# First round of a trunk kernel rewritten: order of the loads, split of the casts, place of a small fp32 product, and the gate as one product

### What does this kernel compute?

```
h    = rms_norm(x, norm_g);  proj = h @ w_in            # 1024 -> 3584: q f i z_a | u v z_b
forget = lb + (1 - lb) * sigmoid(f);  k = 1 - forget
o_a  = hgrn2(silu(q), log(forget), k, i, state)          # recurrence, 4 heads of 128, returns the state too
o_a  = rms_norm(o_a, hgrn_norm_g) * silu(z_a)            # the gate
v_n  = layer_norm(gelu(v), ln_g, ln_b)
o_b  = gelu(u) * (w_causal @ v_n + b_s) * silu(z_b)      # w_s: per head 128 x 128, causal within a chunk
y    = rms_norm(x + concat(o_a, o_b) @ w_out, final_norm_g)
```

### What does the change do?

- The order of the loads: the weights of the first seven groups go ahead of most constants. The identity in bf16 rides in the parameter tile, and `reset` is written by POOL instead of being loaded.
- The first tiles: the second tile's normed rows have a buffer of their own (`xn1`, which lies in `kk`), the squares go to `szb`, and PE forms F of the first two tiles before it turns the sample tile.
- The casts: of each eight chunks ACT takes three and DVE five, where each took four.
- `prepare` moves from behind Q of round 0 to behind F of round 1, and its bias row is added by one product of 512 columns for each bank, where there were four of 128.
- The gate: `hgrn_norm_g` is folded into w_out as it is cast, and mixA is one product of 512 columns, where it was four of 128.
- The sample tile's scores are four products of 128x128, where they were eight smaller ones.
- The order of the calls is new on all engines, in round 0 and 1 above all, and in some places of the later rounds. On ACT F of round 1 now stands ahead of the cast of the first sample state.

```diff
--- before.py
+++ after.py
...
-        idb = sb("idb", [128, 128], BF16)
...
-        par = sb("par_sb", [128, 40])
+        par = sb("par_sb", [128, 104])
+        idb = par[:, 40:104].bitcast(BF16)
...
-        bsrow = gv[0][0:1, :]
-        bsrowS = gv[1][0:1, :]
+        xn1 = f2(kk[:])
+        bsrow = C_P[0:1, :]
+        bsrowS = C_S[0:1, :]
-        smask = Sst[:, 0:256]
+        smask = t1[0][:].bitcast(F32)
...
+        ACT_CHUNKS = ((2,), (4, 6))
+        DVE_CHUNKS = ((0, 1, 3), (5, 7))
+        ACT_ALL, DVE_ALL = 27, 45
+        def cast_of(k):
+            gi, c = divmod(k, 8)
+            mine = ACT_CHUNKS[0] + ACT_CHUNKS[1]
+            if c in mine:
+                return a_cast, 3 * gi + mine.index(c) + 1
+            mine = DVE_CHUNKS[0] + DVE_CHUNKS[1]
+            return v_cast, 5 * gi + mine.index(c) + 1
...
                 for bk, W32, row, done in ((SC, WcT32, bsrow, t_cP), (OB, WbdT32, bsrowS, t_cS)):
+                    take(bk)
+                    e.matmul(banks[bk][:], ones1[:], row, start=True, stop=False)
                     for h in range(4):
-                        o = banks[bk][:, hs(h)]
-                        e.matmul(o, b_bc[:, hs(h)], W32[:, hs(h)], start=True, stop=False)
-                        mm = e.matmul(o, ones1[:], row[:, hs(h)], start=False, stop=True)
+                        mm = e.matmul(banks[bk][:, hs(h)], b_bc[:, hs(h)], W32[:, hs(h)], start=False, stop=(h == 3))
...
                 for c in range(8):
-                    mm = e.transpose(pb[:, hs(c)], xn[:, hs(c)], idb[:])
+                    mm = e.transpose(pb[:, hs(c)], (xn1 if xo(i) == 1 else xn)[:, hs(c)], idb[:])
...
                 w.wait_ge(g_QS, 1)
                 w.wait_ge(g_KS, 1)
-                scores_of(KtS, QtS, 0, t_scS)
+                for h in range(4):
+                    mm = e.matmul(banks[SC][:, hs(h)], KtS[:, h, :], QtS[:, h, :], start=True, stop=True)
+                mm.then_inc(t_scS, 1)
...
-            xT(0), xT(1), xT(SI), F(0, 0), F(0, 1), FS(), Q(0, 0), QS(), prepare(), ZA(0, 0), Q(0, 1), ZA(0, 1), ZAS(), ZBS(), ZB(0, 0), ZB(0, 1)
-            US(), U(0, 0), scores_sample(), U(0, 1), V(0), V(1), V(SI), I(0), xT(2), scores(0), I(1), I(SI), xT(3), F(1, 0), F(1, 1), scores(1)
-            o_u(0), state(1, 0), ZA(1, 0), mix(0), Q(1, 0), Q(1, 1), state(1, 1), onT(0), o_u(1), mix(1), ZA(1, 1), ZB(1, 0), out(0, 0), out(0, 1)
-            ZB(1, 1), onT(1), state(1, 2), xT(4), U(1, 0), U(1, 1), state(1, 3), out(1, 0), V(2), out(1, 1), V(3), xT(5), I(2), I(3)
+            xT(0), xT(1), F(0, 0), xT(SI), F(0, 1), FS(), QS(), Q(0, 0), Q(0, 1), ZA(0, 0), ZA(0, 1), ZAS(), ZBS(), ZB(0, 0), US(), ZB(0, 1)
+            U(0, 0), scores_sample(), U(0, 1), V(0), V(1), V(SI), I(0), scores(0), xT(2), I(1), I(SI), xT(3), F(1, 0), F(1, 1), prepare(), o_u(0)
+            scores(1), state(1, 0), ZA(1, 0), Q(1, 0), onT(0), state(1, 1), mix(0), Q(1, 1), o_u(1), ZA(1, 1), mix(1), out(0, 0), ZB(1, 0), ZB(1, 1)
+            out(0, 1), state(1, 2), xT(4), onT(1), U(1, 0), U(1, 1), state(1, 3), V(2), out(1, 0), V(3), out(1, 1), xT(5), I(2), I(3)
             for r in range(2, NR - 1):
                 (a, b), (c, d), (n0, n1), s = TILES[r - 1], TILES[r], following(r), SI if r == SQ else None
-                o_turn(r), mix(s), F(r, 0), scores(a), F(r, 1), scores(b), o_u(a), state(r, 0), ZA(r, 0), onT(s), Q(r, 0), out(s, 0), out(s, 1)
-                Q(r, 1), mix(a), state(r, 1), onT(a), o_u(b), ZA(r, 1), ZB(r, 0), mix(b), out(a, 0), out(a, 1), ZB(r, 1), state(r, 2), onT(b)
-                U(r, 0), xT(n0), U(r, 1), state(r, 3), out(b, 0), V(c), V(d), out(b, 1), I(c), xT(n1), I(d)
...
+                        gain = ghn[:, c:c + 1] if c < 4 else 1.0
+                        e.activation(w_out_sb[:, c, 512 * hf:512 * hf + 512], wst[k % NSLOT], AF.Copy, scale=gain).then_inc(a_cast, 1)
...
-                w.wait_ge(t_xT, x)
-                e.activation(xn[:], xin[x % 2][:], AF.Square, accum_out=ssx[x % 2][:]).then_inc(a_xsq, 1)
+                if x in (1, 2):
+                    w.wait_ge(a_xsq, x)
+                    w.wait_ge(g_xn, x - 1)
+                elif x >= 3:
+                    w.wait_ge(t_xT, x)
+                e.activation(f2(szb[:]) if x < 3 else xn[:], xin[x % 2][:], AF.Square, accum_out=ssx[x % 2][:]).then_inc(a_xsq, 1)
...
-            xsq(0), bounds(), cast(0, 0), xsq(1), xsq(SI), cast(0, 1), cast(1, 0), F(0, 0), F(0, 1), cast(1, 1), FS(), ln(0), lnS(), cast(2, 0)
-            QS(), cast(2, 1), Q(0, 0), cast(3, 0), spatial_bias(), cast(3, 1), Q(0, 1), ZA(0, 0), cast(4, 0), ZA(0, 1), expsS(), exps(0), ZAS()
-            cast(4, 1), ZB(0, 0), ZBS(), cast(5, 0), cast(5, 1), ZB(0, 1), U(0, 0), US(), U(0, 1), cast(6, 0), gvv(0), gvv(1), cast(6, 1), vh(0)
-            gvv(SI), xsq(2), cast(7, 0), vh(1), vh(SI), xsq(3), cast(7, 1), cast(8, 0), cast(8, 1), s0c(1, 0), s0c(1, 1), F(1, 0), F(1, 1), oq(1, 0)
-            osq(0), ln(1), ZA(1, 0), xsq(4), Q(1, 0), Q(1, 1), s0c(1, 2), oq(1, 1), s0c(1, 3), osq(1), ZB(1, 0), ZA(1, 1), exps(1), ZB(1, 1), fsq(0)
-            oq(1, 2), U(1, 0), oq(1, 3), U(1, 1), fsc(0), xsq(5), gvv(2), gvv(3), vh(2), vh(3)
+            xsq(0), cast(0, 0), bounds(), xsq(1), cast(0, 1), xsq(SI), cast(1, 0), F(0, 0), F(0, 1), cast(1, 1), FS(), cast(2, 0), ln(0), cast(2, 1)
+            cast(3, 0), lnS(), QS(), cast(3, 1), Q(0, 0), Q(0, 1), ZA(0, 0), ZA(0, 1), cast(4, 0), exps(0), expsS(), cast(4, 1), ZBS(), ZAS()
+            cast(5, 0), ZB(0, 0), ZB(0, 1), cast(5, 1), US(), U(0, 0), U(0, 1), xsq(2), cast(6, 0), gvv(0), cast(6, 1), gvv(1), vh(0), gvv(SI)
+            cast(7, 0), vh(1), xsq(3), cast(7, 1), cast(8, 0), vh(SI), F(1, 0), cast(8, 1), F(1, 1), xsq(4), s0c(1, 0), spatial_bias(), ln(1)
+            s0c(1, 1), osq(0), oq(1, 0), ZA(1, 0), oq(1, 1), s0c(1, 2), Q(1, 0), Q(1, 1), osq(1), ZA(1, 1), exps(1), ZB(1, 0), ZB(1, 1), oq(1, 2)
+            s0c(1, 3), fsq(0), xsq(5), U(1, 0), U(1, 1), gvv(2), oq(1, 3), vh(2), gvv(3), fsc(0), vh(3)
...
-                for h in range(4):
-                    z = szaS[:, h, :] if i == SI else sza[i // 2 % 2][:, h, 128 * (i % 2):128 * (i % 2) + 128]
-                    op = e.scalar_tensor_tensor(mixT[y % 2][:, h, :], onT_ps[:, hs(h)], ghn[:, h:h + 1], z, ALU.mult, ALU.mult)
-                op.then_inc(v_mixA, 1)
+                z = szaS[:] if i == SI else sza[i // 2 % 2][:, :, 128 * (i % 2):128 * (i % 2) + 128]
+                e.tensor_tensor(mixT[y % 2][:, 0:4, :], onT_ps.rearrange("v (h t) -> v h t", h=4), z, ALU.mult).then_inc(v_mixA, 1)
...
-            bounds(), cast(0, 0), xT(0), cast(0, 1), xT(1), xT(SI), cast(1, 0), cast(1, 1), kks(0), kksS(), spatial(), scan(0), cast(2, 0)
-            cast(2, 1), E(0), cast(3, 0), cast(3, 1), scanS(), cast(4, 0), cast(4, 1), cast(5, 0), cast(5, 1), scS(), cast(6, 0), bn(0), vr(0)
-            bn(1), vr(1), bn(SI), cast(6, 1), vr(SI), cast(7, 0), dcs(), I(0), vout(SI), cast(7, 1), cast(8, 0), xT(2), xT(3), cast(8, 1), I(1)
-            I(SI), khm(1, 0), sc(0), spb(0), sc(1), khm(1, 1), kks(1), rs(0), snew(1, 0), upd(0), onn(0), spb(1), t1f(0), khm(1, 2), mixA(0)
-            snew(1, 1), scan(1), khm(1, 3), E(1), rs(1), t1f(1), onn(1), add(0, 0), add(0, 1), mixA(1), rf(0), snew(1, 2), xT(4), snew(1, 3)
-            add(1, 0), upd(1), add(1, 1), bn(2), bn(3), xT(5), I(2), vr(2), vr(3), I(3)
+            cast(0, 0), xT(0), bound_logits(), cast(0, 1), xT(1), cast(1, 0), bounds(), xT(SI), cast(1, 1), kks(0), kksS(), cast(2, 0), cast(2, 1)
+            cast(3, 0), scan(0), cast(3, 1), scanS(), E(0), cast(4, 0), dcs(), cast(4, 1), cast(5, 0), spb(0), cast(5, 1), cast(6, 0), cast(6, 1)
+            bn(0), scS(), vr(0), bn(1), spatial(), vr(1), khm(1, 0), bn(SI), cast(7, 0), vr(SI), xT(2), sc(0), I(0), cast(7, 1), xT(3), I(1)
+            cast(8, 0), cast(8, 1), khm(1, 1), kks(1), vout(SI), I(SI), sc(1), scan(1), rs(0), snew(1, 0), onn(0), upd(0), spb(1), t1f(0), khm(1, 2)
+            mixA(0), E(1), rs(1), snew(1, 1), t1f(1), onn(1), upd(1), add(0, 0), add(0, 1), snew(1, 2), rf(0), khm(1, 3), mixA(1), xT(4), snew(1, 3)
+            bn(2), add(1, 0), vr(2), xT(5), add(1, 1), bn(3), I(2), vr(3), I(3)
...
+            def resets():
+                e.memset(reset[:], 1.0).then_inc(g_reset, 1)
+                w.wait_ge(g_reset, 1)
+                e.memset(reset[:, 0:1024].rearrange("p (j t) -> p j t", t=128)[:, :, 0:1], 0.0).then_inc(g_reset, 1)
+                e.memset(resetS.rearrange("p (j t) -> p j t", t=8)[:, :, 0:1], 0.0).then_inc(g_reset, 1)
             def zeros():
                 e.memset(sTm[0][:], 0.0).then_inc(g_zero, 1)
                 e.memset(sTm[1][:], 0.0).then_inc(g_zero, 1)
                 e.memset(sTmS[:], 0.0).then_inc(g_zero, 1)
-                w.wait_ge(v_wc, 4)
...
-                e.tensor_scalar(xn[:], xin[x % 2][:], rsx[x % 2][:], 1.0, ALU.mult, ALU.mult).then_inc(g_xn, 1)
+                if x == 2:
+                    w.wait_ge(t_xT, 1)
```

(76 more changed lines are left out.)

52 lines of the change are left out of this document (24 added, 28 removed).

### What does the profiler show before the change?

One profiled execution on the slowest core, in us unless ns is written; L12 is line 12 of the kernel. 1 busy time (PEld: TensorE's weight loads), 2 busy tenths in 40 slices (PEclk: granted clock), 3 DMA queues, 4 the chain that ended last, 5 costly groups with the idle time before them and its releaser, 6 DMA issues.

```text
span 402.7 us, 9036 instructions; the slowest of 8 cores (397.5 to 402.7 us)
## 1 busy us (share of the span) xinstructions
PE 337.2 (84%) x2824; PEld 239.4 (59%) x2824; DVE 263.6 (65%) x631; ACT 266.2 (66%) x523; POOL 209.9 (52%) x183
## 2 busy tenths in 40 slices
PE   0189979586989889998999899999999999899570
PEld 0167767254864676567656765767658756548430
DVE  0338304585866788578857786878667956896860
ACT  2439498745883699559855986477848874857522
POOL 2220052432566347744685368617991886485725
PEclk9998698896999999999999999999999999999996
DMA  7989999953351636251535143600351302200513
GB/s 197 321 283 261 283 297 296 259 198 113 125 180 30 210 107 184 63 227 55 158 116 199 54 132 106 208 2 33 128 166 45 107 30 77 106 1 2 162 74 130
DMA packets 36913, 57.61 MB, mean 143 GB/s; under 512 B 2946, under 2 KB 20226, under 8 KB 36868
## 3 DMA queue, kind: packets, MB, share of 16 engines
q1 hardware_dynamic: 36868, 57.05, 44.7%
HBM read 43.15 MB, written 13.89 MB: 142 GB/s over the span
## 4 chain that ended last, share of the span: by engine, by line
PE 44%; DVE 17%; issue 13%; ACT 12%; POOL 6%; DMA 5%; POOLq 1%; DVEq 1%; ACTq 0%; SPq 0%
PE bank L308 20%; PE bank L330 9%; PE bank L453 7%; DVE bb L781 3%; DMA sza<-w_in 2%; ACT mixT L680 2%; DMA s0buf<-s 2%; ACT Tt L544 2%; POOL rso L1076 2%; DVE xres L955 1%; DVE vrs L825 1%; DVE mixT L945 1%; DVE t L929 1%; DVE stat L812 1%; PE bank L281 1%
## 5 line engine op out<-in xcount | busy, mean ns | idle before, releaser
L308 PE MATMUL bank<-hT,w_in_sb 128*128 128x256 bf16 x1280 | 155.2, 279 | 7.4 <-ACT Tt L536 3.0
L308 PEld LDWEIGHTS bank<-hT,w_in_sb 128*128 128x128 bf16 x1280 | 126.1, 100 | 27.9 <-issue 9.2
L330 PE MATMUL bank<-w_in_sb,hT 128*128 128x512 bf16 x272 | 64.2, 385 | 5.3 <-DVE w_in_sb L742 4.1
L453 PE MATMUL bank<-w_out_sb,mixT 128*128 128x512 bf16 x272 | 62.8, 379 | 2.3 <-DVE mixT L945 1.9
L1076 POOL TENSOR_TENSOR rso<-rso,mhalf 128x4 f32<-128x4 f32 x17 | 20.8, 1223 | 59.7 <-DVE rso L909 59.7
L330 PEld LDWEIGHTS bank<-w_in_sb,hT 128*128 128x128 bf16 x272 | 26.2, 99 | 36.7 <-issue 8.4
L1091 POOL TENSOR_TENSOR xres<-xres,gf_bc 128x1024 f32<-128x1024 f32 x17 | 44.0, 2586 | 3.2 <-ACT xres L687 3.2
L453 PEld LDWEIGHTS bank<-w_out_sb,mixT 128*128 128x128 bf16 x272 | 25.8, 98 | 32.1 <-issue 3.7
L635 ACT ACTIVATE vhat<-gv,vrs 128x512 bf16<-128x512 f32 x16 | 13.0, 811 | 33.6 <-DVE vrs L825 33.6
L1110 POOL TENSOR_TENSOR mixT<-t,gu 128x512 bf16<-128x512 bf16 x16 | 19.5, 1219 | 22.5 <-DVE t L929 22.1
L955 DVE TENSOR_TENSOR xres<-bank,xres 128x512 f32<-128x512 f32 x34 | 23.1, 687 | 11.1 <-PE bank L453 11.1
(11 more groups left out here) (157 smaller groups left out, 677.4 us busy)
## 6 DMA issues: line engine op xcount, KB each, us to landing
xin<-xp SPq DMA_DIRECT2D x16, 512.0 KB, 6.4
xres<-xp SPq DMA_DIRECT2D x16, 512.0 KB, 4.7
yp<-xres SPq DMA_DIRECT2D x16, 512.0 KB, 3.2
xres<-w_in SPq DMA_DIRECT2D x20, 256.0 KB, 7.4
s0buf<-s SPq DMA_DIRECT2D x16, 256.0 KB, 3.0
ss_o<-s0buf SPq DMA_DIRECT2D x16, 256.0 KB, 2.5
mixT<-w_in SPq DMA_DIRECT2D x8, 256.0 KB, 8.6
s0buf<-w_in SPq DMA_DIRECT2D x5, 256.0 KB, 8.8
```

Of the source, the lines that this page charges most:

```text
L308: mm = e.matmul(banks[bk][:, bl * 256:(bl + 1) * 256], w_in_sb[:, c, col:col + 128], hT[r % 2][:, c, :], start=(c == 0), stop=(c == 7))
L330: mm = e.matmul(banks[bk][:], src[:, c, :], w_in_sb[:, c, 512 * g:512 * g + 512], start=(c == 0), stop=(c == 7))
L453: mm = e.matmul(banks[bk][:], mixT[yo(i) % 2][:, c, :], w_out_sb[:, c, 512 * hf:512 * hf + 512], start=(c == 0), stop=(c == 7))
```

### What were the times without the change?

| | before |
|---|---|
| time, median of 3 runs | 409.77 us (406.29 to 433.13) |
| time of the profiled execution, and its span | 404.59 us, 402.7 us |
| busy: PE, DVE, ACT, POOL | 84%, 65%, 66%, 52% |
| HBM read | 43.15 MB |
| chain that ended last, by engine | PE 44%, DVE 17%, issue 13%, ACT 12%, POOL 6%, DMA 5% |
| stretch of 110 to 155 us (a round with all weights there) | PE busy 40.52 us of 45, DMA share 0.44 |
| gate of one head on DVE (line 945), 64 of them | 343 ns each |
| F of round 1: first half starts, second half's queue ends | 87.27 us, 90.9 us |
| ZA of round 1 starts | 96.45 us |

### What happened to the run time?

The kernel now needs 2.5% less time.

The changed kernel takes 396.56 us (median; 394.48 to 397.3), beside 408.03 us for the kernel before in the same comparison: ratio 0.9747, 95% interval 0.971 to 0.9785. It is faster by 2.5%. In some executions of several kernels here (two of six of the changed kernel with the old gate) the cores of one die were granted a lower clock and the time was up to 440 us: the medians count them, the ratios and their intervals do not.

A forecast was written before the change was run, and what follows sets the result against it. Loads bound round 0, PE everything from I on. 6.7 us earlier at I, minus 6.6 for prepare, plus about 5 for the stall, plus 2 to 3 later: 7 to 8 us less than 407, so 400 us, range 393 to 408.

The forecast's parts named there:

- about 5 for the stall and the low clock behind it: Round 1: reading F before the sample state, with prepare filling part of ACT's wait, saves about 5 us.
- 6.7 at I: Round 0: with about 2.1 MB of constants no longer ahead of I's weights, PE starts I 6.7 us earlier.
- prepare on PE's path, 6.6 us: Round 1: prepare now stands where PE is the bound; 16 pairs of products at 0.41 us add 6.6 us.
- Two to three us from the gates and fewer stalls in later rounds: Later rounds: one gate product instead of four of 0.343 us, and fewer PE stalls, save 2 to 3 us.
- The other side: First round: late constants delay w_out's casts and states and crowd DVE; prepare waits, 6.6 us added, 414 us; slower: chance 0.07.

### Why the time came out in the range, but not where the prediction saw it

**The main cause of the measured 2.5% is the new order of calls from round 2 to the end.** With the old order alone put back there, the changed kernel took 407.25 us, ratio 0.9982 (0.9945 to 1.0019) to the kernel before. With that order and the new gate in the kernel before, and its old first round, it took 394.32 us, ratio 0.9664 (0.9557 to 0.9771). From the start of round 2 to the end the kernels with the old order take 267.1 to 267.7 us, those with the new one 255.8 to 259.3 us. In the kernel before PE waited 3.4 us in round 3, in the changed one 1.8 us, and over the whole stretch PE's idle time on the slowest core fell from 32.4 to 24.9 us.

**The total.** The prediction was 400 us, within 393 to 408, by 7 to 8 us less than a typical 407. Measured were 396.56 beside 408.03 us, 11.5 us less. The range held it, but the sum's terms were not what happened, and that they came near the total is in part luck: the first round was to bring about 5 us in all and brought none that can be seen, and the later rounds, with the gate, were to bring 2 to 3 us and brought 9.8 in the traces. A gain of over 2%, which is what came, had a chance of 0.45, a little less than one within 2%.

**The step that failed: "about 5 for the stall and the low clock behind it", and with it the first round (the loads, the casts, prepare and the order of rounds 0 and 1) as the place of the gain.** By its terms the first round was to bring 5.1 us (6.7 at I, less 6.6 for prepare, and 5 for the stall); round 2 begins at 134.8 us, where it was 133.3 us, in the mean of the cores (two kernels with the same lists of rounds 0 and 1 differ by 2.0 us there). The first part came as forecast: PE was to start I at about 70.5 us, as 2.1 MB of constants no longer lie ahead of its weights, and it did so at about 70 us, where it had been 77.22 us. In the timeline of PE in the kernel after, the first row is V and, behind it without a wait, most of I's first eight products:

```profile
64.51 6.85 PE L343 MATMUL bank<-w_in_sb,hT 128*128 128x512 bf16 x31 [0.52 <-ACT gu L635]
...
75.03 0.61 PE L306 MATMUL bank<-par_sb,xn 128*128 128x128 bf16 x8 [2.99 <-POOL xn L1040]
...
83.35 1.01 PE L306 MATMUL bank<-par_sb,xn 128*128 128x128 bf16 x8 [2.58 <-DVE Vt L868]
85.30 5.82 PE L321 MATMUL bank<-hT,w_in_sb 128*128 128x256 bf16 x32 [0.94 <-DVE hT L785]
91.05 1.12 PE L292 MATMUL bank<-C_P,ones 1*128 1x512 f32 x2
92.10 1.16 PE L294 MATMUL bank<-xres,b_bc 128*128 128x128 f32 x8
...
98.23 0.26 PE L392 MATMUL bank<-Spb,Qt 128*128 128x128 bf16 x1 [2.83 <-ACT C_S L714]
```

The lead of 7 us is gone at 91.05 us, where F of round 1 is through; before it was through at 90.9 us. It was spent on new waits, 2.99 us for the normed rows of x and 2.58 us for a bank, and on the clock: with these gaps F's 32 products took 5.82 us, where they took 3.65 us before. The timeline of DVE in the kernel after shows the wait for the bank:

```profile
80.88 0.69 DVE L785 COPY hT<-bank 128x1024 bf16<-128x1024 bf16 x1 [3.02 <-PE bank L343]
...
82.41 0.68 DVE L868 CAST Vt<-bank 128x512 bf16<-128x512 f32 x1
```

The copy of the next round's transposed rows overwrites what I of the sample tile reads, so it has to wait for it. In the new list it stands ahead of the copy of I's first bank, which had been ready and now waits too. Then the old stall for the sample state was removed, as forecast. It had been, in the timeline of PE in the kernel before,

```profile
96.45 3.57 PE L308 MATMUL bank<-hT,w_in_sb 128*128 128x256 bf16 x16 [3.02 <-ACT Tt L536]
```

with 3.57 us for 16 products behind it, where 32 took 3.65 us at the full clock. Another came for it: the copies of C_P and C_S on ACT stand behind the cast of the first state, and PE waits 2.83 us for them, as the timeline of ACT shows:

```profile
96.38 0.63 ACT L683 ACTIVATE s0b<-s0buf 128x512 bf16<-128x512 f32 x1 [3.53 <-DMA s0buf<-s]
...
97.39 0.59 ACT L714 ACTIVATE C_S<-bank 128x512 f32<-128x512 f32 x1
```

F is read by ACT 5.8 us earlier in the mean of the cores, but that is no gain as long as what PE does next doesn't start earlier. The states did not come sooner either: they are still loaded behind all weights, and in the mean of the cores ACT casts the first one from 92.9 us, where it was 90.4 us (92.5 us in the kernel before with the new gate alone).

**prepare on PE's path, 6.6 us.** It did come onto it: PE was taken up from 91.05 to 95.4 us, 4.35 us instead of 6.6, and with the wait to 98.23 us. The forecast counted the sixteen products of the old form, but in the new one the bias row is one product for each bank, ten in all. Its price in the whole was mis-sized too. With prepare and its load back in round 0 the kernel took 395.87 us, ratio 0.9699 (0.9645 to 0.9754), and round 2 began 1.0 us earlier: waits fill the time that it leaves, 3.16 us for the first sample state and the sample tile's values, 2.08 us for the normed rows of the recurrence. The states are loaded only after the last cast, as the prediction said, and that wasn't changed.

**Two to three us from the gates and fewer stalls in later rounds.** The mechanism was named, its size was not seen: it is 9.8 us by the start of round 2 and the end. The gate has a small part. In the kernel before, the new gate alone gave a ratio of 0.9967 (0.9927 to 1.0007), and putting the old one back in the changed kernel gave 0.9804 (0.9729 to 0.9879) for 0.9747, with overlapping intervals, and 1.5 us more from round 2 to the end. The rest is the order. The stop that could have been read from the trace of before was the wait for the bank that ACT reads ZA from, 1.9 us in round 3 alone and 5.5 us in three waits over the rounds; in the changed kernel they are 1.9 us in all.

**The other side** (constants behind the weights, and DVE with five of eight casts, crowd the first round, 414 us) was half right. PE did wait 6.6 us, to 53.90 us, for the casts of the fifth group, though not only because DVE had five of eight: for 2.6 us of it DVE stood ahead of those casts at a small copy that waits for ACT, and then the two casts took 3.67 us beside products on POOL. w_out's last cast ends at 89.1 us in the mean of the cores, where it was 86.9 us (88.6 us with the new gate alone), so a delay by the constants is not cleanly resolved. The first round brought nothing; but the later rounds paid for more than that.

**What stays open.** How the later order's gain divides among its moves: one, the reads of F ahead of the states' casts on ACT, was shown to give 0.5 us a round in rounds 2 to 4; the others, on five engines, weren't parted. Whether the first round's rewriting loses 2 to 3 us, as the middles of two overlapping intervals have it, or nothing, isn't settled either. What the later order brings with the old gate and the old first round was not run.

### What carries over to other kernels?

When one diff has a large, visible part and many small moves in a loop, cost the loop first: here 0.4 to 2.7 us from each of six stages outweighed all that was done to the loads. Take a milestone for each round in both traces before a cause is named; it shows at once in which stage the time changed. And a step that is made to start earlier gives nothing if the lists of the other engines aren't moved with it: look for what stands, in program order, between a result that is ready and the engine that waits for it.

### What did the runs show of the hardware that was not expected?

A cast on DVE that takes 0.47 to 0.49 us alone took as long as a product on POOL that ran at the same time. The timeline of DVE in the kernel after:

```profile
49.95 0.22 DVE L830 COPY dcolS<-s0buf 128x64 f32<-128x64 f32 x1 [4.33 <-ACT s0buf L624]
50.08 3.67 DVE L765 TENSOR_SCALAR w_in_sb<-xres,par_sb 128x512 bf16<-128x512 f32 x2
53.67 1.38 DVE L765 TENSOR_SCALAR w_in_sb<-s0buf,par_sb 128x512 bf16<-128x512 f32 x1
54.97 1.37 DVE L765 TENSOR_SCALAR w_in_sb<-Qt,par_sb 128x512 bf16<-128x512 f32 x1
56.27 2.35 DVE L765 TENSOR_SCALAR w_in_sb<-Kh,par_sb 128x512 bf16<-128x512 f32 x1
...
60.86 0.47 DVE L765 TENSOR_SCALAR w_in_sb<-gu,par_sb 128x512 bf16<-128x512 f32 x1
```

That of PE:

```profile
53.90 3.57 PE L333 MATMUL bank<-hT,w_in_sb 128*128 128x128 bf16 x32 [6.57 <-DVE w_in_sb L765]
```

and that of POOL:

```profile
51.16 2.31 POOL L1050 TENSOR_TENSOR Qt<-qs,E 128x1024 bf16<-128x1024 bf16 x1
53.43 1.34 POOL L1084 TENSOR_TENSOR KhTm<-s0b,s0buf 128x512 bf16<-128x512 bf16 x1
54.91 1.16 POOL L1089 TENSOR_TENSOR KhTm<-KhTm,s0buf 128x512 bf16<-128x512 bf16 x1
56.02 2.31 POOL L1060 TENSOR_TENSOR Kt<-kk,bb 128x1024 bf16<-128x1024 bf16 x1
```

The casts of 1.38 and 2.35 us end with the products of 1.34 and 2.31 us beside them: by these times DVE gets no share, it waits until POOL is done. Five casts took 8.77 us, where 2.4 us is their time alone. PE waited 6.6 us for the first two of them, but DVE began these only at 50.08 us, behind a copy that had waited 4.33 us for ACT, so at most 2.7 us of PE's wait (3.67 us for two casts, 1.0 us alone) is the price of POOL's products. In the kernel before, POOL's products lay at 54.5 to 62.5 us, and two casts fell among them: one that began 0.2 us before a product ended took 0.49 us, its time alone, and one that began 0.5 us into a product took 1.95 us. This was read from the traces; no run moved POOL's products alone. The Trainium skill says in "SBUF — State Buffer", section "Who interferes with whom", that `copy`, `cast` and `tensor_scalar` of DVE in their 2-port modes and GpSimd contend for a shared pair of ports: whoever issues first has it for a whole instruction, and the other fully blocks. By that rule a cast that comes second waits for POOL's product to end, and the trace agrees: 1.38 us beside 1.34 us.

TensorE's clock. View of windows of the kernel after, busy time of PE, PEld, DVE, ACT and POOL, granted clock, DMA:

```profile
75.00:85.30 10.30, 6.71 (x31) 3.17 (x33) 4.93 (x12) 4.33 (x8) 3.77 (x5) 0.72 0.98 296
85.30:91.00 5.70, 5.70 (x32) 4.05 (x32) 2.66 (x7) 3.05 (x5) 0.00 (x0) 0.61 0.35 135
```

and of the kernel before, the stretch in which it forms the same F:

```profile
87.30:90.90 3.60, 3.60 (x34) 3.05 (x36) 3.48 (x8) 0.00 (x0) 0.00 (x0) 1.00 0.26 75
```

Of the two levels, 2.4 and 1.2 GHz, mostly the lower one was granted behind a stretch with gaps, even while PE was busy all the time. In the kernel before, the higher one was granted throughout this stretch. So waits cost more than their own length: 2.99, 2.58 and 0.94 us in the 13 us ahead of F, and 2.2 us in F's products behind them (5.82 us for 3.65).
